# Rotary partners fetched by DMA become a permutation matmul, and the retention's block-diagonal state becomes two 64-row products

## The edit

The DMA fetch of the partners goes. TensorE multiplies each half of `rr` for q and k by the signed 128x128 permutation `perm` into a PSUM bank (16 f32 matmuls of 512 columns in all), VectorE multiplies that by the sines into `K1`, and GpSimd keeps the cosine product and the addition. In the retention, the state is 64 columns for each head instead of a block-diagonal 128x128 with zeros: one 128-row matmul of 128 columns becomes two 64-row matmuls of 64 columns that accumulate behind the score products, which shrink from 128 to 64 columns each and go to two banks.

```diff
@@ memory
-    k.ST, at = put("ST", [128, 2, 128], at)
+    k.ST, at = put("ST", [128, 2, 64], at)
@@ row_free: what the copy of the next row waits for
-        n = k.rot_no(p, j, 1)
-        return [("rot_in", n - 1, 3), ("rot_in", n, 3), ("rot_mul", p, j, 1)]
+        return [("rot", p, j, 1), ("rot_mul", p, j, 1)]
@@ tensor, retention
-            if c:
-                pe.wait_ge(*at("rt_st", n - 1))
-                pe.matmul(k.rt_both, k.QR[:, y, sl], k.ST[:, z, :].rearrange("p (h n) -> p h n", h=2), start=True, stop=True)
             pe.wait_ge(*at("rt_sd", n))
             for h in range(2):
-                m = pe.matmul(k.PS[:, 512 * 5 + 128 * h:512 * 5 + 128 * h + 128], k.SD[:, z, 128 * h:128 * h + 128],
-                              k.VB[:, y, c, :], start=c == 0, stop=True, skip_group_check=c > 0)
+                r = slice(64 * h, 64 * h + 64)
+                if c and h == 0:
+                    pe.wait_ge(*at("rt_st", n - 1))
+                m = pe.matmul(ps(5 + h, 64), k.SD[:, z, 128 * h:128 * h + 128], k.VB[:, y, c, 64 * h:64 * h + 64],
+                              start=True, stop=c == 0)
+                if c:
+                    m = pe.matmul(ps(5 + h, 64), k.QR[r, y, sl], k.ST[r, z, :], start=False, stop=True)
@@ tensor, behind the two halves of each projection
+            if c in "qk":
+                for half in range(2):
+                    b = bank.next()
+                    take(b)
+                    if half == 0:
+                        pe.wait_ge(*at("rw", c, j, 1))
+                    pe.matmul(ps(b), k.mat("perm"), k.rr[:, half_of(half)], start=True,
+                              stop=True).then_inc(*up(("full", b), "rot", c, j, half))
@@ vector, behind the two halves' ticks
+            if c in "qk":
+                for half in range(2):
+                    sl, b = half_of(half), bank.next()
+                    dve.wait_ge(*at("rot", c, j, half))
...
+                    dve.tensor_tensor(k.K1[:, 2 + nrot % 2, :], ps(b), k.CS[:, 1, sl], ALU.mult).then_inc(
+                        *up(("free", b), "rot_sin", nrot))
@@ gpsimd, rotary
-            if n == 0:
-                pool.wait_ge(*at("turned"))
-                pool.tensor_scalar(k.CS[:, 1, :], k.CS[:, 1, :], k.turned, None, ALU.mult).then_inc(*up("rot_g", "sines"))
-                pool.wait_ge(*at("sines"))
-            pool.wait_ge(*at("rot_in", n, 3))
-            pool.tensor_tensor(other, other, k.CS[:, 1, sl], ALU.mult).then_inc(*up("rot_g", "rot_sin", n))
-            pool.wait_ge(*at("rot_sin", n))
-            pool.tensor_tensor(dst[:, sl], dst[:, sl], other, ALU.subtract).then_inc(
+            pool.wait_ge(*at("rot_sin", nrot))
+            pool.wait_ge(*at("rot_mul", c, j, half))
+            pool.tensor_tensor(dst[:, sl], dst[:, sl], k.K1[:, 2 + nrot % 2, :], ALU.add).then_inc(
@@ sync: four DMAs for each half of q and k go
-            sp.dma_start(k.K1[dst, 2 + half, :], k.rr[src, half_of(half)]).then_inc(*up(("d_t", half), "rot_in", n, z))
```

More of the change, by code:

```diff
@@ L58, in __init__ @@
                      "yn_a", "yn_v", "conv", "prep_a", "prep_v", "prep_g", "ix_a", "ix_v", "topk", "ret_a", "ret_v",
-                     "rot_g", "q_hi", "q_lo",
+                     "rot_g", "rot_v", "q_hi", "q_lo",
                      "silu", "sum", "n_lo", "top_a", "used", "snap", "g_hi", "g_lo", "s1", "sums", "uv", "nx", "t", "t_hi", "t_lo", "t_lv",
@@ L71, in __init__ @@
                 self.sems[name, j] = Sem(nc.alloc_semaphore(f"s_{name}{j}"), 16)
-        for name in ("d_ys", "d_b", "d_qa", "d_qb", "d_g"):
+        for name in ("d_ys", "d_b", "d_qa", "d_qb", "d_g", "d_h"):
             for j in range(4):
-                self.sems[name, j] = Sem(nc.alloc_semaphore(f"s_{name}{j}"), 16)
-        for name in ("d_h", "d_t"):
-            for j in range(2):
                 self.sems[name, j] = Sem(nc.alloc_semaphore(f"s_{name}{j}"), 16)
@@ L403, in memory @@
     k.IKr, at = put("IKr", [128, T], at, F32R)
-    k.RB, at = put("RB", [128, T], late + 58 * T + 384)
+    k.RB, at = put("RB", [128, T], late + 58 * T + 64)
     k.TJ, _ = put("TJ", [128, 512], at)
@@ L416, in memory @@
     k.KD, at = put("KD", [128, 2, 128], at)
-    k.ST, at = put("ST", [128, 2, 128], at)
+    k.ST, at = put("ST", [128, 2, 64], at)
     k.bst, at = put("bst", [128, 16, 6], at)
-    k.bag = k.sml[:, 296:328].rearrange("p (e s) -> p e s", s=2)
-    k.rsd, k.turned = k.sml[:, 328:344], k.sml[:, 102:103]
+    k.bag, at = put("bag", [128, 16, 2], at)
+    k.rsd, at = put("rsd", [128, 16], at)
     tail = at
@@ L439, in memory @@
     k.one, at = put("one", [128, 1], at)
-    k.rt_both = k.PS[:, 512 * 5:512 * 5 + 384].rearrange("p (h n) -> p h n", h=2)[:, :, 0:64]
     k.gq1, k.gq2 = k.sml[:, 100:101], k.sml[:, 101:102]
@@ L592, in row_free @@
         p = {"k": "q", "v": "k"}[c]
-        n = k.rot_no(p, j, 1)
-        return [("rot_in", n - 1, 3), ("rot_in", n, 3), ("rot_mul", p, j, 1)]
-    def rot_no(c, j, half):
-        return 4 * j + 2 * (c == "k") + half
+        return [("rot", p, j, 1), ("rot_mul", p, j, 1)]
     k.tmp_free, k.x_ready, k.sum_free, k.root_free = tmp_free, x_ready, sum_free, root_free
-    k.h_free, k.hn_free, k.row_free, k.rot_no = h_free, hn_free, row_free, rot_no
+    k.h_free, k.hn_free, k.row_free = h_free, hn_free, row_free
 def tensor(pe, k):
@@ L1359, in vector @@
     dve.memset(k.ZC[:, 0:2], 0.0).then_inc(*up("conv", "zpad"))
-    dve.wait_ge(*at("mats"))
-    dve.tensor_reduce(k.turned, k.mat("perm"), mybir.AxisListType.X, ALU.add).then_inc(*up("prep_v", "turned"))
     def conv_c(j, half, b):
@@ L1894, in retention @@
             if n == 0:
-                dve.memset(k.ST[:, :, :], 0.0).then_inc(*up("ret_v", "st_zero"))
                 dve.wait_ge(*at("dq"))
@@ L1907, in retention @@
                     dve.wait_ge(*at("rt_st", n - 1))
-                elif j == 0:
-                    dve.wait_ge(*at("st_zero"))
                 for h in range(2):
                     r = slice(64 * h, 64 * h + 64)
-                    sc = slice(64 * h, 64 * h + 64)
                     o = slice(512 * 7 + 64 * h, 512 * 7 + 64 * h + 64)
                     if c == 0:
-                        i = dve.tensor_copy(k.ST[r, 1 - z, sc], k.PS[r, o])
+                        i = dve.tensor_copy(k.ST[r, 1 - z, :], k.PS[r, o])
                     else:
-                        i = dve.scalar_tensor_tensor(out=k.ST[r, 1 - z, sc], in0=k.ST[r, z, sc], scalar=gcol[r, :],
+                        i = dve.scalar_tensor_tensor(out=k.ST[r, 1 - z, :], in0=k.ST[r, z, :], scalar=gcol[r, :],
                                                      in1=k.PS[r, o], op0=ALU.mult, op1=ALU.add)
@@ L1951, in vector @@
     bg2.add(topk())
+    nrot = 0
+    bank.of, bank.n = (0, 1, 2), 0
     for j in range(4):
@@ L1955, in vector @@
                 walk(8, 3, {}, tick)
+                bank.next()
                 tick()
+            if c in "qk":
+                for half in range(2):
+                    sl, b = half_of(half), bank.next()
+                    dve.wait_ge(*at("rot", c, j, half))
+                    if nrot == 0:
+                        dve.wait_ge(*at("cs"))
+                    if nrot >= 2:
+                        dve.wait_ge(*at("rot_added", nrot - 2))
+                    dve.tensor_tensor(k.K1[:, 2 + nrot % 2, :], ps(b), k.CS[:, 1, sl], ALU.mult).then_inc(
+                        *up(("free", b), "rot_sin", nrot))
+                    nrot += 1
+            if c == "v":
+                bank.next(), bank.next()
         bg.drain()
@@ L2716, in retention @@
                 act.wait_ge(*at("rt_turn", j - 1))
-            act.activation(k.YT[:, c, :].rearrange("p (h n) -> p h n", h=2), k.rt_both, ACT.Copy).then_inc(
+            yv = k.PS[:, 512 * 5:512 * 7].rearrange("p (h n) -> p h n", h=2)[:, :, 0:64]
+            act.activation(k.YT[:, c, :].rearrange("p (h n) -> p h n", h=2), yv, ACT.Copy).then_inc(
                 *up(("free", 5), "rt_out", n))
@@ L3082, in gpsimd @@
     use()
+    nrot = 0
     def rotary(c, j, dst):
+        nonlocal nrot
         for half in range(2):
-            n, sl = k.rot_no(c, j, half), half_of(half)
-            other = k.K1[:, 2 + half, :]
+            sl = half_of(half)
             pool.wait_ge(*at("rw", c, j, half))
-            if n == 0:
+            if nrot == 0:
                 pool.wait_ge(*at("cs"))
@@ L3095, in rotary @@
             pool.tensor_tensor(dst[:, sl], k.rr[:, sl], k.CS[:, 0, sl], ALU.mult).then_inc(*up("rot_g", "rot_mul", c, j, half))
-            if n == 0:
-                pool.wait_ge(*at("turned"))
-                pool.tensor_scalar(k.CS[:, 1, :], k.CS[:, 1, :], k.turned, None, ALU.mult).then_inc(*up("rot_g", "sines"))
-                pool.wait_ge(*at("sines"))
-            pool.wait_ge(*at("rot_in", n, 3))
-            pool.tensor_tensor(other, other, k.CS[:, 1, sl], ALU.mult).then_inc(*up("rot_g", "rot_sin", n))
-            pool.wait_ge(*at("rot_sin", n))
```

(9 more changed lines are left out.)

## What the kernel has to compute

```python
def rotary(x, pos):
    ...
    x1, x2 = x[..., :half], x[..., half:]
    return jnp.concatenate([x1 * cos - x2 * sin, x1 * sin + x2 * cos], axis=-1)

def chunkwise_retention(q, k, v):
    ...
    def step(state, xs):
        qc, kc, vc = xs
        scores = jnp.einsum('bihd,bjhd->bhij', qc, kc) * inner_decay[None]
        inner = jnp.einsum('bhij,bjhd->bihd', scores, vc)
        cross = jnp.einsum('bihd,bhde->bihe', qc, state) * query_decay
        new_state = state * chunk_decay + jnp.einsum('bjhd,bjhe->bhde', kc * key_decay, vc)
        return new_state, inner + cross
```

## Baseline

| what | value |
|---|---|
| median of 3 executions | 2775.47 us (2774.55 to 2775.79) |
| the profiled execution's own time, its span | 2775.47 us, 2774.2 us |
| TensorE busy over the span | 96% |
| VectorE, ScalarE, GpSimd busy | 48%, 37%, 43% |
| chain that ended last | TensorE 84%, VectorE 7%, issue 3%, ScalarE 2%, GpSimd 2%, DMA 1% |

### Its profile

The page is one execution under the profiler, slowest core; times in us unless marked ns, Lnnn a source line. Parts: engine busy times, 40 slices in busy tenths (PEclk is TensorE's granted clock), DMA queues, the critical chain, the costliest instruction groups (busy, mean ns, idle before and its releaser), DMA issues.

```text
span 2774.2 us, 35098 instructions
## 1 busy us (share of the span) xinstructions
PE 2652.9 (96%) x12632; PEld 2164.7 (78%) x12632; DVE 1320.4 (48%) x2536; ACT 1020.0 (37%) x1904; POOL 1192.7 (43%) x843
## 2 busy tenths in 40 slices
PE   7999999999899999999988899977999999999999
PEld 6876767778788888887876677766987888888887
DVE  4113333528666664225346888657716433333222
ACT  5323334224333333124235565445524333333210
POOL 2110001345666667344422644144335666666441
PEclk9999999999999999999999999989999999999999
DMA  3110011411222226220222111121041222216311
GB/s 130 35 46 31 32 38 39 166 69 69 76 84 79 85 89 234 92 69 21 88 69 80 57 56 56 61 73 35 32 156 58 99 84 77 91 69 243 104 57 69
DMA packets 81387, 221.67 MB, mean 80 GB/s; under 512 B 8992, under 2 KB 21568, under 8 KB 80832
## 3 DMA queue, kind: packets, MB, share of 16 engines
q1 hardware_dynamic: 81216, 219.43, 22.2%
HBM read 168.01 MB, written 47.19 MB: 78 GB/s over the span
## 4 chain that ended last, share of the span: by engine, by line
PE 84%; DVE 7%; issue 3%; ACT 2%; POOL 2%; DMA 1%; SPq 0%; DVEq 0%; ACTq 0%; POOLq 0%
PE PS L877 9%; PE PS L879 9%; PE PS L878 9%; PE PS L636 8%; PE PS L638 8%; PE PS L637 8%; PE PS L895 5%; PE PS L896 5%; PE PS L897 5%; PE PS L747 3%; PE PS L758 3%; PE PS L1151 2%; PE PS L737 1%; PE PS L1132 1%; PE PS L671 1%
## 5 line engine op out<-in xcount | busy, mean ns | idle before, releaser
L636 PE MATMUL PS<-Hh,Wl 128*128 128x512 f32 x1072 | 443.8, 414 | 19.6 <-DVE Hl L1255 10.9
L2889 POOL TENSOR_TENSOR Wl<-Wr,Wh 128x1024 fp32r<-128x1024 f32 (+1 forms) x79 | 178.4, 2260 | 620.6 <-ACT Wh L2129 620.6
L638 PE MATMUL PS<-Hh,Wh 128*128 128x512 f32 x1072 | 425.3, 397 | 0.0
L637 PE MATMUL PS<-Hl,Wh 128*128 128x512 f32 x1072 | 425.1, 397 | 0.0
L2949 POOL TENSOR_TENSOR RG<-RW,RG 128x512 fp32r<-128x512 f32 x176 | 244.1, 1390 | 144.8 <-ACT RG L2365 144.6
L1621 DVE TENSOR_TENSOR XA<-PS,XA 128x512 f32<-128x512 f32 x192 | 132.5, 691 | 332.8 <-PE PS L897 332.8
L895 PE MATMUL PS<-Hh,RG 128*128 128x512 f32 x704 | 274.9, 391 | 0.5 <-issue 0.4
L896 PE MATMUL PS<-Hl,RG 128*128 128x512 f32 x704 | 274.6, 390 | 0.0
L897 PE MATMUL PS<-Hh,RG 128*128 128x512 f32 x704 | 274.4, 390 | 0.0
L636 PEld LDWEIGHTS PS<-Hh,Wl 128*128 128x128 f32 x1072 | 208.2, 194 | 64.8 <-issue 15.3
L877 PE MATMUL PS<-Hh,RG 128*128 128x512 f32 x640 | 249.2, 389 | 0.0
(11 more groups left out here) (350 smaller groups left out, 5166.4 us busy)
## 6 DMA issues: line engine op xcount, KB each, us to landing
RW<-in_wg SPq DMA_DIRECT2D x44, 512.0 KB, 3.5
RW<-in_wu SPq DMA_DIRECT2D x44, 512.0 KB, 4.5
R<-in_wd SPq DMA_DIRECT2D x88, 256.0 KB, 3.0
hgscr<-GB SPq DMA_DIRECT2D x44, 512.0 KB, 2.6
G<-hgscr SPq DMA_DIRECT2D x40, 512.0 KB, 6.8
Wr<-in_wi SPq DMA_DIRECT2D x23, 512.0 KB, 3.3
Wr<-in_wo SPq DMA_DIRECT2D x16, 512.0 KB, 3.3
spill<-X SPq DMA_DIRECT2D x16, 512.0 KB, 2.7
```

The lines of the kernel that those rows point to most:

```text
L636: pe.matmul(ps(b), k.Wl[:, s, wc], xh[:, kx, sl], start=kk == 0, stop=False)
L637: pe.matmul(ps(b), k.Wh[:, s, wc], xl[:, kx, sl], start=False, stop=False)
L638: i = pe.matmul(ps(b), k.Wh[:, s, wc], xh[:, kx, sl], start=False, stop=kk == nk - 1)
L2889: pool.tensor_tensor(k.Wl[:, s, 0:w], k.Wr[:, s, 0:w], k.Wh[:, s, 0:w].bitcast(F32), ALU.subtract).then_inc(*up("w_lo", "w_lo", u))
```

## Expected

The prediction took TensorE as the limit in the retention stage, busy 56.3 of 60 us. Its terms, 14.1 + 6.2 + 8.8 - 6.0 = 23.1 us more, gave 2799 us, between 2787 and 2810.

## Timing with the edit

New time over old: 1.007, so slower.

The changed kernel takes 2793.42 us in the median (2792.82 to 2796.9), the kernel before 2775.01 us beside it: ratio 1.007, 95% interval 1.0053 to 1.0088, slower by 18.4 us. The predicted direction and range hold; two of the four terms of the sum do not, and a fifth was missing. The spans of the two profiled executions differ by 2793.8 - 2774.2 = 19.6 us.

A forecast was written before the change was run, and what follows sets the result against it.

The forecast's parts named there:

- predicted direction and range: Whole kernel: slower, with chance 0.93, at 2799 us, between 2787 and 2810; faster 0.03, the same 0.04.
- the four terms of the sum: On TensorE: permutation matmuls 14.1, retention products 6.2, new waits for copies 8.8, shorter first wait -6.0; sum 23.1 us.
- 16 permutation matmuls: TensorE's rotary permutation: each f32 matmul of 512 columns takes 0.88 us, 16 of them add 14.1 us.
- retention products: Retention on TensorE: 64 columns cost what 128 did; one more matmul, 0.22 us, in each of 28 chunks, 6.2 us more.
- new waits for ScalarE's copies: Permutation on TensorE waits for ScalarE's copy of the half just finished: eight waits of about 1.1 us, 8.8 us more.
- first wait of the transposition of v: At the start, v's copy waits less for GpSimd's shorter rotary of k: 7.1 us shrinks to 1.1, 6 us back.
- The rival that the prediction named: Retention's 64-row, 64-column matmuls at half price save some 0.3 us per chunk, copies hidden: about 2772 us; faster 0.03.

## Review

### Why the time rose by 18 us, and not by the predicted sum

The prediction's total of 23 us came near the measured 18.4 us by luck: its errors cancelled. Term by term, from the traces:

| term | predicted us | traces, us |
|---|---|---|
| 16 permutation matmuls | +14.1 | 16 x 0.86 = +13.8 |
| retention products | +6.2 | 28 x (1.35 - 0.67) = +19.0 |
| new waits for ScalarE's copies | +8.8 | +4.1 |
| first wait of the transposition of v | -6.0 | 0.8 - 7.1 = -6.3 |
| waits for the score product, and slow matmuls behind them | none | -9.1 + 2.1 - 3.4 + 1.5 = -8.9 |
| sum | +23.1 | +21.7 |

The row above the sum: three output steps of the kernel before took 3.97, 3.80 and 3.58 us in place of 0.67 and take 1.42 to 1.43 in place of 1.35 now, 9.1 us less; but 2.1 us of waits now stand ahead of these steps. Behind them, 17 matmuls of the kernel before went at about 0.43 us and not 0.23, 3.4 us in sum; in the changed kernel seven do, behind the last of the three, 1.5 us. The list is not complete: it leaves out slow matmuls elsewhere in the stage, in either kernel, and two waits of 1.3 and 0.7 us that only the kernel before has. The two profiled executions differ by 19.6 us.

**The main cause.** The split state makes the kernel slower. With the two 64-row products alone the kernel took 2792.4 us, ratio 1.0056 to the kernel before; with the permutation matmul alone 2773.2 us, ratio 0.999; with both 1.007. So beside the split state, too, the permutation costs little: the intervals of 1.0056 (1.0041 to 1.0071) and 1.007 (1.0053 to 1.0088) overlap. Each chunk's output step, from its first product to the state's update, takes 1.35 us in place of 0.67. Putting the same four products of a chunk in another order, both 128-row ones first, shortened the step to 0.85 us, 28 x 0.50 = 14.0 us of the 19.0 us, and the kernel to 2783.0 us, ratio 1.0023.

**The permutation matmul's own time** was predicted from a 128-column f32 matmul of 0.22 us, times four: 0.88 us. It measured 0.86 us. This step was right.

**The retention products: the failed step.** The prediction held that 64 columns cost what 128 do, and that each chunk therefore pays for one more matmul, 0.22 us. The first half is right: in a first chunk, which has no state yet, four records of 64 columns took 0.39 us, and 0.44 us at 128. What it missed is the interleaving of 128-row and 64-row products: the step grew by 0.68 us and not 0.22. The rival that the prediction named, 64-row products at half the price with two heads beside each other, did not come either: even with them side by side the step took 0.85 us. The trace of before already had a hint: TensorE's weight loads had a gap of 0.36 us, 32 times, 11.4 us in sum, ahead of each chunk's 64-row products of k and q, with nothing that released them ("issue"):

```profile
PEld PS L1037 <- issue: 11.4, 32, 0.4
```

The Trainium skill, "TensorEngine Tiling (Array Packing)", section "Key Properties", says that changing the tiling mode, not just the tile, drains TensorE; the reordered kernel is in line with that, with 0.50 us less for each chunk at two changes fewer. Since the two 64-row products also stand beside each other there and may overlap, the price of one change is not shown.

**The waits for the copies** were taken from the transposition of v: 1.1 us, eight times. There were two, 4.1 us in sum, in the first pair, where no retention runs yet. In the other pairs the woven-in output step of 1.35 us runs between the projection and the permutation and covers the copy. Behind v's projection the weave has an empty step, so that the wait of its transposition stays at 0.9 to 1.1 us. The step that failed is that one consumer's wait was carried over to another without looking at what stands before it in the queue.

**The wait at the start**, of the first transposition of v, shrank as predicted, from 7.1 to 0.8 us.

**What was not foreseen.** The kernel before lost about 4.65 us in each of three pairs: two instructions of VectorE's search, six columns wide, took 2.30 and 1.18 us in place of 0.17 because each started 0.1 us after a GpSimd instruction and ended with it. TensorE waited 2.57 us for the score product behind them and then ran five or six projections at a granted clock of about 0.50. The change shifts GpSimd's and VectorE's order, and those waits fall to 0.70 us each. With three of the search's operands in PSUM, and nothing else changed, the kernel before fell to 2762.1 us (ratio 0.9949) and none of those instructions was stretched. On top of that kernel the permutation shows its price, 3.7 us from one pair to the next, 0.22% of the whole; so its being free when it was added alone (ratio 0.999) came from the loss of these collisions and not from a cheap product. The Trainium skill, "SBUF — State Buffer", section "Who interferes with whom", says that a VectorE instruction with two SBUF inputs contends with a GpSimd instruction that reads SBUF, that one in a 2-port mode contends with GpSimd too, and that whichever issues first blocks the other for the whole instruction. This trace agrees: 2.30 us behind GpSimd's 2.38 us, both ending within 0.02 us, and 0.17 us at most with an operand in PSUM.

Still open: the permutation alone came out 0.1% faster, where its matmuls and waits, less the waits that shrank, add up to level or a little slower.

### What to carry to other kernels

Price a small matmul with its neighbours: 128-row and 64-row products that alternate cost 1.35 us here, the same ones grouped 0.85, and 0.67 with a block-diagonal 128-row product, half its cells zero, in place of the two 64-row ones. Before a wait is carried over to a new place in the queue, look at what the engine has to do just ahead of that place. When a tiny VectorE instruction shows a longest time ten times its median, lay GpSimd's timeline beside it; moving one of its operands to PSUM may be the cheapest gain in the kernel.

### What the runs showed of the hardware that was not expected

- TensorE: the same eight f32 records took 1.35 us with 128-row and 64-row products alternating, and 0.85 us grouped.
- VectorE behind GpSimd: a six-column instruction took up to 2.33 us in place of 0.17 us; with an operand in PSUM all 31 took 0.17 us. The search's long counting instructions on the same engine, which write an accumulator, were not stretched: those of 640 columns took 0.87 us beside GpSimd's instructions and without them.
- Such collisions, once in each of three pairs and off TensorE, cost 14 us of 2775 us through three waits and the slow matmuls behind them.
